# Output projection of a decoder layer: its blocks placed two by two behind the gate products of the next pair

### What does this kernel compute?

```python
# y_pool, y_attn: (S, 1024) each before their up-projections to 2048
y_pool = multiscale_pool(u_pool, ...) @ w_pool_up
y_attn = swa_sink_attention(q, k, v, ...) @ w_attn_up
merged = sigmoid(ga) * y_pool + sigmoid(gb) * y_attn     # ga, gb = h @ w_in parts, (S, 2048)
x = x + mod[:, 5] * (merged @ w_o)
# then the second FFN
h = modulate(rms_norm(x, g_ffn2), ...)
x = x + 0.5 * mod[:, 8] * swiglu(h, w_ffn2_gu, w_ffn2_down)
```

### What was edited?

TensorE no longer runs `output(mp - 1)` as one pass behind `gates(mp)`. Each of the 16 products of pair mp is followed by two of the 32 output blocks of pair mp - 1, and VectorE takes its additions in the matching order. The two `w_o` tiles are taken behind the first `ga` product and given back at the end of the pair, so that the order of the loads changes too.

```diff
+    def outputs_behind(mp, mm, tb, w):
+        if 1 <= mp <= OUT:
+            for r in range(8 * (2 * mm + tb) + 2 * w, 8 * (2 * mm + tb) + 2 * w + 2):
+                yield r // 2, r % 2
...
 # TensorE
-                    for what in ("ga", "yp", "gb", "ya"):
+                    for w, what in enumerate(("ga", "yp", "gb", "ya")):
...
                         o.then_inc(*up("gate", key))
+                        for mo, tbo in outputs_behind(mp, mm, tb, w):
+                            output(mp - 1, mo, tbo)
...
+            if 1 <= mp <= OUT:
+                for jj in range(2):
+                    give(("wo", 2 * mp - 2 + jj), "wo", ("wo", mp - 1, 15, 1))
+
+        def output(mp, m, tb):
+            if (m, tb) == (0, 0):
+                for jj in range(2):
+                    tiles["wo", jj] = take(("wo", 2 * mp + jj))
+                e.wait_ge(*at("merged", (mp, 1, 1)))
+            summed("wo", ("wo", mp, m, tb), ...)
         for mp in range(8):
             gates(mp)
-            if 1 <= mp <= OUT:
-                output(mp - 1)
...
 # VectorE, in gates(mp), for i = 0 (yp) and 1 (ya)
+                        for w in (2 * i - 1, 2 * i):
+                            for mo, tbo in outputs_behind(mp, mm, tb, w) if w >= 0 else ():
+                                output(mp - 1, mo, tbo)
                         e.wait_ge(*at("sig", (s, *at_)))
...
+                    for mo, tbo in outputs_behind(mp, mm, tb, 3):
+                        output(mp - 1, mo, tbo)
```

More of the change, by code:

```diff
@@ L597, in gates @@
                         o.then_inc(*up("gate", key))
+                        for mo, tbo in outputs_behind(mp, mm, tb, w):
+                            output(mp - 1, mo, tbo)
                 for kind, what in (("ga", "ga"), ("gb", "gb"), ("up", "ya")):
                     give((kind, m), "gate", (what, mp, mm, 1))
[L601 to L610, removed]
+            if 1 <= mp <= OUT:
[6 more added lines that the diff above has]
+                e.wait_ge(*at("merged", (mp, 1, 1)))
+            summed("wo", ("wo", mp, m, tb),
+                   [(tiles["wo", jj], merged[mp % 4][jj][:, tb * 512:(tb + 1) * 512]) for jj in range(2)], m, 512)
         for mp in range(8):
             gates(mp)
-            if 1 <= mp <= OUT:
-                output(mp - 1)
         K.pops.append(("phase", "f2"))
@@ L1091, in gates, with output @@
                                     op=ALU.add).then_inc(*up("merged", at_))
[L1093 to L1096, removed]
+                    for mo, tbo in outputs_behind(mp, mm, tb, 3):
+                        output(mp - 1, mo, tbo)
+        def output(mp, m, tb):
+            x_add("wo", ("wo", mp, m, tb), ("wo", mp - 1, m, tb) if mp else None, 1, m, *TB2[tb])
         for mp in range(8):
             gates(mp)
-            if 1 <= mp <= OUT:
-                output(mp - 1)
         for tb in range(2):
```

### What does the profiler show before the change?

One profiled execution on the slowest core, in us unless ns is written; L12 is line 12 of the kernel. 1 busy time (PEld: TensorE's weight loads), 2 busy tenths in 40 slices (PEclk: granted clock), 3 DMA queues, 4 the chain that ended last, 5 costly groups with the idle time before them and its releaser, 6 DMA issues.

```text
span 2852.5 us, 42764 instructions; the slowest of 8 cores (2846.0 to 2852.5 us)
## 1 busy us (share of the span) xinstructions
PE 2657.6 (93%) x14435; PEld 1350.6 (47%) x14435; DVE 1401.1 (49%) x2299; ACT 624.7 (22%) x812; POOL 808.1 (28%) x649
## 2 busy tenths in 40 slices
PE   0489999999999999997699999989999999999999
PEld 0256666666666665453233333434444444444444
DVE  0221666666666665625624455252255555555554
ACT  1343333333333311655410000143000000000000
POOL 1157667666666730005510000000000000000000
PEclk9889999999999999999899999999999999999999
DMA  9998778787888863242234343436444444454442
GB/s 213 181 148 145 132 130 140 130 138 133 134 137 137 134 103 60 38 95 32 38 52 78 64 81 60 82 60 103 71 78 66 82 75 78 70 89 74 68 81 119
DMA packets 76529, 280.27 MB, mean 98 GB/s; under 512 B 8608, under 2 KB 9248, under 8 KB 76064
## 3 DMA queue, kind: packets, MB, share of 16 engines
q0 software_dynamic: 71136, 257.46, 54.2%
q1 hardware_dynamic: 5184, 20.07, 2.0%
HBM read 526.53 MB, written 8.39 MB: 188 GB/s over the span
## 4 chain that ended last, share of the span: by engine, by line
PE 90%; DVE 3%; issue 2%; ACT 2%; DMA 2%; another core or an unknown queue 1%; SPq 0%; POOL 0%; DVEq 0%; ACTq 0%; POOLq 0%
PE ps L397 45%; PE ps L373 27%; PE ps L592 8%; PE ps L596 4%; PE ps L466 4%; DMA xT_s<-xT 1%; PE ps L348 1%; ACT hT L678 0%; PE ps L361 0%; DVE sumA L1022 0%; DVE tmpA L892 0%; PE ps L335 0%; ACT hT L664 0%; ACT hT L658 0%
## 5 line engine op out<-in xcount | busy, mean ns | idle before, releaser
L397 PE MATMUL ps<-hT,ring 128*128 128x384 bf16 (+1 forms) x6944 | 1312.1, 348 | 9.8 <-ACT hT L678 9.8
L914 DVE SCALAR_TENSOR_TENSOR xT_s<-ps,der,xT_s 128x384 f32<-128x384 f32 (+1 forms) x1712 | 1031.0, 671 | 82.5 <-PE ps L373 81.6
L397 PEld LDWEIGHTS ps<-hT,ring 128*128 128x128 bf16 x6944 | 679.8, 98 | 611.4 <-issue 15.7
L373 PE MATMUL ps<-act,ring 128*128 128x384 bf16 (+2 forms) x3520 | 681.7, 347 | 0.0
L935 DVE TENSOR_TENSOR act<-sg,ps 128x384 bf16<-128x384 f32 (+1 forms) x220 | 133.6, 608 | 837.2 <-PE ps L397 792.7
L1137 POOL TENSOR_TENSOR acc<-prod,acc 128x2048 f32<-128x2048 f32 x98 | 443.5, 4526 | 154.0 <-ACT prod L707 153.5
L373 PEld LDWEIGHTS ps<-act,ring 128*128 128x128 bf16 x3520 | 339.6, 98 | 308.9 <-issue 0.2
L719 ACT ACTIVATE sg<-ps 128x384 f32<-128x384 f32 (+1 forms) x220 | 116.9, 533 | 1412.4 <-PE ps L397 1412.0
L1127 POOL DMA_DIRECT2D ring<-w_f_gu x176 | 94.7, 538 | 518.5 <-PE ps L397 359.4
L592 PE MATMUL ps<-hT,ring 128*128 128x512 bf16 x1024 | 233.1, 381 | 3.3 <-ACT mixedT L798 3.0
L707 ACT ACTIVATE prod<-ring,scf 128x2048 f32<-128x2048 bf16 x105 | 209.7, 1997 | 44.1 <-POOL acc L1137 43.9
(11 more groups left out here) (104 smaller groups left out, 953.3 us busy)
## 6 DMA issues: line engine op xcount, KB each, us to landing
ring<-w_f_gu POOLq DMA_DIRECT2D x176, 512.0 KB, 7.4
ring<-w_ada POOLq DMA_DIRECT2D x144, 512.0 KB, 10.1
ring<-w_f_down POOLq DMA_DIRECT2D x88, 512.0 KB, 6.6
xT_s<-xT SPq DMA_DIRECT2D x16, 576.0 KB, 41.5
ring<-w_ga POOLq DMA_DIRECT2D x16, 512.0 KB, 5.2
ring<-w_up POOLq DMA_DIRECT2D x16, 512.0 KB, 6.7
ring<-w_gb POOLq DMA_DIRECT2D x16, 512.0 KB, 5.1
ring<-w_o POOLq DMA_DIRECT2D x16, 512.0 KB, 6.7
```

The costliest lines, as they stand in the source:

```text
L373: o = e.matmul(banks[b][:, 0:n], t[:, m * 128:(m + 1) * 128], src, start=i == 0, stop=i == len(parts) - 1)
L397: o = e.matmul(banks[b][:, 0:n], tiles[part, j][:, kc, :], hT[:, kc, b0:b1], start=kc == 0, stop=kc == 15)
L914: e.scalar_tensor_tensor(out=xT[:, m, b0:b1], in0=banks[b][:, 0:b1 - b0], scalar=gate_v[gate][:, m:m + 1], in1=xT[:, m, b0:b1], op0=ALU.mu ...
```

### How long did it take before?

| what | value |
|---|---|
| median of 3 runs | 2856.49 us (2854.27 to 3184.15) |
| profiled execution | its own time 2854.01 us, span 2852.5 us |
| PE (TensorE) busy | 2657.6 us, 93% |
| DVE (VectorE) busy | 1401.1 us, 49% |
| chain that ended last | PE 90%, DVE 3%, issue 2%, ACT 2%, DMA 2% |
| gates and output projection | about 1452 to 1890 us of the span |
| median load, issue to landing | w_ga 5.2, w_gb 5.1, w_up 6.7, w_o 6.7 us |

### What did the forecast say?

The prediction took TensorE as the limit in the gates and VectorE in the output passes between them. From 2856.5 us it took 26.5 us saved and added 2 us of waiting: 2832 us, range 2827 to 2846.

### Faster or slower?

New time over old: 0.9917, so faster.

The changed kernel takes 2831.41 us, the median of 4 runs (2829.39 to 2833.7). Its ratio to the kernel before is 0.9917, with a 95% interval of 0.9905 to 0.9929: 0.8% faster, clear of the noise and inside 2%. (With a fourth run, of 3069.26 us, the plain median of the kernel before became 2962.88 us, against which the change would be 4.4%; the ratio leaves out that run and the one of 3184.15 us, for in executions over 200 us longer the cores of one die ran at a lower granted clock, 0.887 to 0.892 in one of the kernel before at 3104.61 us.)

The account below looks back on a forecast made before the run.

Parts of the forecast that it names:

- the first term of the sum: Whole kernel before the change: a starting time of 2856.5 us, from which the saving was subtracted.
- The saving: Output passes between gates: each falls from 19.0 to 13.7 us, 5.3 us saved, five times, 26.5 us.
- The path: TensorE's chain: all 26.5 us saved lie on it; the tail of three pairs keeps its order and `w_o` wait.
- the new waits: TensorE's waits for late weight loads: 0 to 1.5 us per pair, likely 2 us in all.
- the cover for the `merged` wait: Output blocks behind the first product of a pair: the wait for `merged` hides behind the 3.6 us `ga` product.
- Slack of VectorE: Each quarter of a pair: VectorE has about 7.4 us of work against TensorE's 13.7 us; seven blocks cover its lag.
- The weight ring: Seven weight slots, two holding `w_o` all pair: next pair's `up` and `gb` loads start about 7.8 us before use.
- The rival outcome: Five pair starts: bunched loads hold TensorE more than 5.3 us each, say 7 us; about 2865 us; slower by over 2%: 0.03.

### Why was the prediction right in its mechanism, and where it was wrong?

**The main cause, shown.** The kernel before ran the output projection of a pair as one pass of 32 blocks of two matmuls. TensorE needs 0.43 us for a block and VectorE 0.66 us to add it into x, so once the seven PSUM banks were full TensorE went at VectorE's pace. With VectorE's additions halved in width and nothing moved, a pass fell from 19.02 to 13.81 us, and the stage (from the start of the first `gb` product of pair 0 to the start of the last `ya` product of pair 7) from 419.70 to 393.68 us on every core. Placing the blocks two by two between long products spreads the same additions over time in which VectorE was mostly idle, and reaches the same 393.68 us, except for 0.08 to 3.26 us per core, nearly all of it waiting for weight tiles. The time fell from 2856.49 us (median of the three runs known beforehand) to 2831.41 us, ratio 0.9917 (0.9905 to 0.9929).

**The step that failed.** It is the first term of the sum, the starting time. The prediction subtracted from 2856.5 us, the median of three runs, and so forecast a change of 24.5 us, 0.9%. With a fourth run, of 3069.26 us, the median of the kernel before is 2962.88 us, 106.4 us above that term, and between the plain medians lie 131.5 us, 4.4%. The change did not bring those other 106 us about: its stage got 24.8 us shorter in the mean of the eight cores, which is 0.9%, and the ratio of 0.9917 is in line with that. The prediction gave its starting time no range, though the three runs reached from 2854.27 to 3184.15 us.

**The saving.** The prediction said that a pass falls from 19.0 to 13.7 us, five times, 26.5 us. Measured: 26.0 us (419.70 - 393.68). The small excess comes from taking 0.214 us per matmul out of a window of 234 in 50 us; counted over a whole quarter of a pair it is 0.216 us (13.81 us for 64).

**The path.** It said that all of the saving lies on TensorE's chain, and that the tail behind it stays as it was. Right to about a microsecond: with the new waits the stage fell by 24.8 us in the mean of the eight cores (419.7 to 394.9), and the spans by 23.7 us (2848.3 to 2824.6).

**Luck in the last microsecond.** That 2832 and 2831.41 us agree to 0.6 us is closer than the terms do: the saving was put 0.5 us too high, the new waits 0.8 us too high in the mean (2 us for 1.2), 1.1 us of the saving was lost outside the stage, and the two shortest runs of the kernel before are 2.2 us apart.

**What the move consists of.** The prediction put the saving down to spreading alone and took the cover for the `merged` wait as a condition. With all 32 blocks in one row behind the first product of the next pair, the stage is 415.7 us. So 22.0 us come from the spreading and 4.0 us from the place: directly behind the gates VectorE still owes two gate operations and begins its additions 1.67 us into the pass, behind a 3.45 us product 0.71 us into it. The sum held this part without naming it, since it took the whole pass from the trace. Both parts are VectorE's pace, for with half-width additions in the old place all 26.0 us are gone.

**Slack of VectorE.** The prediction had 7.4 us of VectorE's work in a quarter of 13.7 us. A kernel with each addition done twice, about 12.6 us per quarter, kept the stage at 394.1 to 397.7 us on the four cores of the die whose mean clock stayed at 0.979; the other die had a lower clock up to about 1530 us, which began before the first doubled block, and TensorE kept its full pace behind that (325 matmuls in 70 us). So the change needs neither more banks nor a faster VectorE. The whole-span share of VectorE, 49% before and 50% after, shows nothing of this; in the pass it worked without a gap from 1.67 us on. The Trainium skill says, in "Perfetto Trace Analysis", section on identifying performance opportunities, that the engine with the highest occupancy is the most contended, that this engine can change over time, and that consistent bubbles can point to too little PSUM. The trace agrees with the last two: VectorE sets the pace in the passes alone, with 0.23 us of waiting in each of 22 blocks (0.66 - 0.43), though the profile shows no gap there. The first misleads if read over the whole span.

**The weight ring.** It named `up` and `gb` of the next pair as the loads that could come late, 7.8 us ahead of their use, and estimated 0 to 1.5 us per pair and 2 us in all. Right in kind: these two are waited for and no others in the stage, 1.2 us in the mean of the eight cores and 3.1 us on the slowest (2.5 us for `gb`, 0.5 us for `up`, by the starts of the products). The lead was shorter than it said, 7.0 us for both. The loads that GpSimd issues around the first of these waits, in that core (start, duration, line, tile):

```profile
1533.83 0.53 POOL L1134 DMA_DIRECT2D ring<-w_up  x1 [6.37 <-PE ps L598]
1536.42 0.53 POOL L1134 DMA_DIRECT2D ring<-w_gb  x1 [2.06 <-PE ps L602]
1537.28 0.53 POOL L1134 DMA_DIRECT2D ring<-w_ga  x1 [0.34 <-issue]
1537.83 0.53 POOL L1134 DMA_DIRECT2D ring<-w_up  x1
```

`w_gb` is issued at 1536.42 us and its product could have begun at 1543.42 us, 7.0 us later; with four loads of 512 KB issued within about 4 us it landed after 8.2 us, where w_gb's median was 5.1 us before, and the product began at 1544.80 us. The bunching that the prediction gave as the strongest way to a slower kernel is thus real and small. With the blocks four by four in the first half of each pair and the two `w_o` slots given back half a pair earlier, no core waited any more and the stage was 393.68 us on all eight.

**The rival outcome**, about 2865 us from more than 5.3 us of waiting at each of five pair starts, did not come: the longest single wait for a load in the stage of the changed kernel was 1.4 us.

### What carries over to other kernels?

Where short matmul groups alternate with evacuations (an engine reading a finished sum out of its bank), compare the two per block, not the engines' shares over the span: if an evacuation (0.66 us) takes longer than its group (0.43 us), a long row of such blocks runs at the evacuating engine's pace once the banks are full, and the same blocks strewn between long products cost only their matmuls. Check then what the spreading holds for longer, here two of seven weight slots, and give it back as early as the evacuations allow: half a pair was enough. The profile of this case showed such a wait as busy TensorE time, so look for the count of matmuls per microsecond and for a rhythm in the chain that equals the other engine's.

### What did the runs show of the hardware?

- Where no load was late and the granted clock was 1.00, the stage is equal to 0.02 us on eight cores (393.68 us in two different kernels): a stretch without waits for loads compares kernels better than times that scatter by some microseconds (2829.39 to 2833.7 us in four runs of the changed kernel).
- VectorE's cost per addition from PSUM into fp32: 0.661 us for 512 columns and 0.403 us for 256 (21.15 and 12.90 us for 32 in a row). Half the columns take 61% of the time, so by estimate some 0.15 us per operation do not shrink (2 x 0.403 - 0.661).
- In one execution all four cores of die 0 were granted 0.81 of TensorE's clock in the window from 1440 to 1480 us, at 154 matmuls in 40 us, where die 1 did 184 at 1.00 with the same program. The stage took 401.6 to 410.6 us on die 0 and 394.1 to 397.7 us on die 1. Why one die was held back is open.
